# dt moved from the scan's stationary operand into its mask product

### Which function is being tuned?

```
CB[s, l]   = sum_n B[s, n] * C[l, n]              # one matrix for the group
M[s, l, h] = mask[s, l] * exp(sum of dA between s and l, for head h)
y[l, h, :] += sum_s CB[s, l] * M[s, l, h] * dt[s, h] * x[s, h, :]
```

### Which lines change?

`XD` is gone: GpSimd no longer multiplies x by `dt`, and the eight matmuls take x itself (`XT`) as stationary operand. VectorE's product of `EX` with `CBm` is made head by head, eight `scalar_tensor_tensor` passes over 128x128, each multiplying by the head's column of `dt` as well.

```diff
-        XD = reg(SCR + 3072, 512)
@@ TensorE
                 if step >= 2:
-                    pe.wait_ge(S("XD_ready"), nx + 1)
                     pe.wait_ge(S("masked"), 2 * nx + 2)
...
                         last = mm(P[7][64 * (h % 2):64 * (h % 2) + 64, 128 * (h // 2):128 * (h // 2) + 128],
-                                  XD[:, 64 * h:64 * h + 64], EX[nx % 3][:, 128 * h:128 * h + 128])
+                                  XT[:, c, 512 * g + 64 * h:512 * g + 64 * h + 64], EX[nx % 3][:, 128 * h:128 * h + 128])
@@ VectorE
-            def masked(nx, d):
+            def masked(nx, d, c, g):
...
-                mark(tt(x, x, over(8, CBm)), "masked")
+                for h in range(8):
+                    at = 32 * d + 8 * g + h
+                    ins = stt(x[:, h, :], x[:, h, :], dtt[:, c, at:at + 1], CBm)
+                    if h < 7:
+                        V(ins)
+                    else:
+                        mark(ins, "masked")
...
-                    masked(nx, SSD[i + 1][0])
+                    masked(nx, *(SSD[i + 1][q] for q in (0, 2, 3)))
@@ GpSimd
                 if step >= 2:
-                    if nx:
-                        pool.wait_ge(S("dg_done"), nx)
-                    mark(tt(XD.rearrange("p (h e) -> p h e", h=8), xg, heads(dtt[:, c, hs])), "XD_ready")
                     nx += 1
```

### Where does the old version spend its time?

One profiled execution on the slowest core, in us unless ns is written; L12 is line 12 of the kernel. 1 busy time (PEld: TensorE's weight loads), 2 busy tenths in 40 slices (PEclk: granted clock), 3 DMA queues, 4 the chain that ended last, 5 costly groups with the idle time before them and its releaser, 6 DMA issues.

```text
span 2733.5 us, 38631 instructions
## 1 busy us (share of the span) xinstructions
PE 2548.6 (93%) x15473; PEld 1529.2 (56%) x15473; DVE 886.8 (32%) x1611; ACT 540.2 (20%) x1083; POOL 380.5 (14%) x505
## 2 busy tenths in 40 slices
PE   7999998999999999899898789999999999899996
PEld 4446766886433334334233268787887787744442
DVE  3667277123111111111111135451012446422214
ACT  2221234102222112122121122321001323310001
POOL 2000355101101111101111100221110011000110
PEclk9999899999999999999999799999999999999998
DMA  7334553439999999999999961127443211589997
GB/s 263 123 125 158 199 167 102 152 125 393 419 419 419 419 420 420 419 420 419 420 420 419 420 233 64 62 68 277 149 136 134 101 55 62 226 329 423 423 423 302
DMA packets 170361, 733.10 MB, mean 268 GB/s; under 512 B 13940, under 2 KB 43280, under 8 KB 108608
## 3 DMA queue, kind: packets, MB, share of 16 engines
q1 hardware_dynamic: 163440, 712.03, 65.7%
q0 software_dynamic: 6336, 18.37, 1.8%
q10 hardware_dynamic: 400, 0.15, 0.0%
HBM read 717.66 MB, written 12.85 MB: 267 GB/s over the span
## 4 chain that ended last, share of the span: by engine, by line
PE 42%; SPq 8%; DMA 5%; DVE 2%; issue 1%; ACT 1%; POOL 0%; DVEq 0%; ACTq 0%; PEldq 0%; POOLq 0%
PE P L836 41%; SPq L761 8%; DMA R<-in_w_gate_up 2%; DVE R L1920 2%; DMA R<-in_moe_w_down 1%; DMA R<-in_w_down 1%; DMA R<-in_moe_w_up 1%; PE P L839 1%; DVE R L1926 0%; ACT R L2832 0%; SPq L726 0%; SPq L745 0%; ACT L2832 0%; ACT ea L2832 0%; DVE R L2713 0%
## 5 line engine op out<-in xcount | busy, mean ns | idle before, releaser
L836 PE MATMUL P<-R 128*32 128x256 f32 (+11 forms) x7652 | 1017.5, 429 | 87.2 <-DMA R<-in_w_down 29.3
L836 PEld LDWEIGHTS P<-R 128*64 128x64 f32 (+5 forms) x7652 | 504.4, 144 | 561.4 <-issue 392.1
L836 PE MATMUL P<-R,WS 128*128 128x256 f32 (+1 forms) x2144 | 567.3, 422 | 5.4 <-ACT R L2832 2.1
L2832 ACT ACTIVATE R<-P 128x512 f32<-128x512 f32 (+3 forms) x382 | 181.4, 480 | 1633.3 <-PE P L836 1343.4
L836 PEld LDWEIGHTS P<-R,WS 128*128 128x128 f32 x2144 | 406.1, 192 | 147.3 <-issue 99.8
L836 PE MATMUL P<-WS,R 128*32 128x256 f32 (+5 forms) x2712 | 405.7, 493 | 32.1 <-DMA WS<-in_w_gate_up 13.0
L836 PE MATMUL P<-xT,WS 128*128 128x256 f32 (+2 forms) x1728 | 399.3, 384 | 6.8 <-ACT xT L2832 3.5
L836 PEld LDWEIGHTS P<-xT,WS 128*128 128x128 f32 (+2 forms) x1728 | 317.0, 188 | 67.9 <-issue 18.2
L836 PEld LDWEIGHTS P<-WS,R 128*32 128x32 f32 (+2 forms) x2712 | 153.0, 132 | 248.7 <-issue 184.0
L1920 DVE TENSOR_TENSOR R<-P,R 128x512 f32<-128x512 f32 (+2 forms) x166 | 93.9, 579 | 508.6 <-PE P L836 453.9
L3415 POOL PARTITION_BROADCAST R<-R x180 | 120.9, 672 | 695.7 <-DMA R<-in_b_gate_up 341.8
(11 more groups left out here) (222 smaller groups left out, 916.4 us busy)
## 6 DMA issues: line engine op xcount, KB each, us to landing
R<-in_w_gate_up SPq DMA_DIRECT2D x167, 1024.0 KB, 26.4
WS<-in_w_gate_up SPq DMA_DIRECT2D x89, 1024.0 KB, 26.6
R<-in_w_down SPq DMA_DIRECT2D x85, 1024.0 KB, 26.5
WS<-in_w_in SPq DMA_DIRECT2D x60, 1024.0 KB, 7.7
WS<-in_w_down SPq DMA_DIRECT2D x43, 1024.0 KB, 26.6
R<-in_moe_w_gate SPq DMA_DIRECT2D x22, 1408.0 KB, 15.7
R<-in_moe_w_up SPq DMA_DIRECT2D x18, 1408.0 KB, 17.4
WS<-in_w_mod SPq DMA_DIRECT2D x24, 1024.0 KB, 7.6
```

Of the source, the lines that this page charges most:

```text
L836: return nc.tensor.matmul(out, lhsT, rhs, start=start, stop=stop, skip_group_check=True)
L2832: return nc.scalar.activation(out, in_, f, **kw)
```

### What were the times without the change?

| | |
|---|---|
| median of 3 runs | 2734.68 us (2731.29 to 2736.81) |
| profiled execution, own time | 2735.16 us |
| profiled execution, span | 2733.5 us |
| mean granted TensorE clock | 0.974 of full speed |
| TensorE busy (matmul) | 2548.6 us, 93% of the span |
| VectorE busy | 886.8 us, 32% |
| ScalarE busy | 540.2 us, 20% |
| GpSimd busy | 380.5 us, 14% |

### What happened to the run time?

Run time went up by 0.65%.

The changed kernel takes 2752.04 us (2749.2 to 2756.13, 5 runs) against 2734.82 us for the kernel before: a ratio of 1.0065, 95% interval 1.0054 to 1.0077, or 17.2 us slower. The profiled execution spans 2752.6 us against 2733.5.

What follows compares the result with a forecast made beforehand. TensorE was taken to set the scan's pace, with VectorE close behind; losses of 4 to 5, perhaps 1, and 2 to 3 us summed to about 8 us slower than 2734, so 2742 us, 2733 to 2755 eight times in ten.

Steps and rivals of the forecast that it cites:

- the mechanism that the forecast named: Scan, VectorE: the mask product in eight passes takes 1.35 us more for each of 16 steps, 22 us of VectorE time.
- three terms: Scan: 4 to 5 us lost in the later stretch, perhaps 1 in the earlier, 2 to 3 in the remaining seven steps.
- VectorE holds TensorE up in the scan, and the delay reaches the end: Later scan stretch: VectorE needs 41.8 us of 40, costing 4 to 5 us; TensorE stays full behind the scan.
- GpSimd's removed pass: Scan: 16 GpSimd passes at 1302 ns, about 21 us, not expected on the path because GpSimd is half idle.
- the pass: VectorE's mask product: eight 128x128 passes at about 291 ns and gaps of some 0.03 us, about 2.6 us against 1.23.
- Collisions may make the passes longer, and fewer GpSimd passes give some of that back; I set the two off against each other.: Scan, VectorE against GpSimd: longer passes from collisions and relief from fewer GpSimd passes cancel, so no time was added.
- idle time that was to take most of the longer product: Earlier scan stretch: four products add 5.4 us to VectorE's 29.5; 10.5 idle us take most, leaving perhaps 1 us.

### Why was the prediction right in direction and short in size?

The forecast was slower, 2742 us with a range of 2733 to 2755; measured were 2752.04 us, in the upper part of the range, with a loss of 17.2 us where 8 were the likeliest. The direction came by the mechanism that the forecast named, a longer mask product on VectorE; that the time stayed inside the range owes more to the range's width than to the sum, whose three terms, one for each part of the scan, were all too small.

**The main cause, as measured:** the mask product in eight short VectorE passes instead of one wide one. Put alone into the kernel before, with x times `dt` still made on GpSimd and still read by TensorE, it took 2756.22 us against 2734.17, the whole loss. In the changed kernel the product's VectorE time rose from 27.9 to 69.9 us: about 25 us are the passes' own (44.8 against 19.6 undisturbed), about 17 are collisions with GpSimd's passes (25.1 against 8.3).

**Right: VectorE holds TensorE up in the scan, and the delay reaches the end.** TensorE's waits for VectorE in the scan grew from 6.6 to 20.8 us, and the 17.6 us by which TensorE leaves the scan later are still 17.2 in the total.

**Right: GpSimd's removed pass was not what mattered.** TensorE's waits for GpSimd fell by 2.7 us only, and with that pass kept beside the eight short ones the time did not differ measurably from the change's.

**Mis-sized: the pass.** It was taken as 291 ns, like a plain product of 128x128. A pass that also multiplies by a column takes 350 ns undisturbed, so eight cost 3.06 us with their gaps, and 1.83 more than the wide pass's 1.23, not 1.35. That is 29 us in place of 22. Eight plain products, which do take 291 ns undisturbed, cost the kernel before 16.4 us, eight passes with a column of ones 22.0: the column was worth 5.6 us, and with plain passes the loss was still twice the forecast's 8.

**Failed: "Collisions may make the passes longer, and fewer GpSimd passes give some of that back; I set the two off against each other."** They don't cancel. The collisions on the mask product grew by 16.8 us, and the relief on VectorE's other passes was about 10.5. Nor did most of that relief come from fewer GpSimd passes: with all of them kept beside eight short passes it was 8.7 us. A wide pass is held up only at its start, by the GpSimd pass under way (it took 1.22 to 2.48 us), and then the next GpSimd pass waits for it. Eight short ones leave eight gaps, and a waiting GpSimd pass gets in at one after the other and holds the next short pass up: beside GpSimd passes of about 0.8, 0.8, 1.04 and 1.90 us stood VectorE passes of 0.70, 0.77, 1.09 and 1.94. The Trainium skill describes the lock on its page "SBUF — State Buffer", section "Summary: rules for kernel authors": where a VectorE instruction has two SBUF inputs and the GpSimd instruction reads SBUF, the second to issue is blocked until the first has finished. By these durations the trace agrees. With GpSimd's 16 longest passes moved to ScalarE the mean pass fell from 546 to 372 ns and the kernel from 2752.0 to 2743.1 us, while the same move in the kernel before made that one 7 us slower: the move alone gains nothing, so the gain goes with the collisions that it took away.

**Failed too: idle time that was to take most of the longer product.** The forecast let 8 of VectorE's 22 us reach the end: 2 to 3 in the scan's first seven output steps, 1 in the next four, where 10.5 idle us of VectorE were to take the rest, and 4 to 5 in the last five. Measured were 6.9, 3.2 and 7.5 us. Of VectorE's 31.5 us more, 17.2 arrived. With four wider passes VectorE was busy only 18.3 us longer, less than the forecast's 22, and the kernel still lost 9.8, more than its 8. An idle sum over a stretch didn't tell which waits of TensorE a longer product would lengthen.

**Left out: the clock.** The waits were not the whole price. In the scan TensorE's mean granted clock fell from 0.98 to 0.94 of full speed (0.83 in the stretch from 480 to 500 us), and the same matmuls kept it busy 5.5 us longer, beside 11.9 us more of standing idle.

What stays open: how much of the eight passes' own 25 us would reach the end if nothing collided. With GpSimd's long passes moved to ScalarE in both kernels, eight passes (2743.12 us) cost 1.2 us more than one wide pass (2741.97), which is within the measurement; but TensorE waited there 11 to 12 us for another product of GpSimd's, behind which a longer VectorE product can hide.

### What carries over to other kernels?

Splitting one wide VectorE pass into short ones costs more than the fixed time of each: beside a busy GpSimd the gaps let its passes in, so count the GpSimd passes that fall into the product's stretch and add their length, not a percentage. To fold a factor into a pass, look first for a form that keeps the pass wide; if it must be split, four passes cost about half of what eight did. Idle time summed over a stretch is no measure of what a longer pass costs: follow which engine waits for it, step by step. And work taken off an engine that was half idle need not pay: 16 GpSimd passes fewer gained nothing measurable here.

### What did the runs show of the hardware that was not expected?

- A `scalar_tensor_tensor` with a per-partition column takes 350 ns on 128x128 and 484 on 128x256; a plain two-input product takes 291 on 128x128, and a `scalar_tensor_tensor` with a constant in the column's place 424 on 128x256 (elsewhere in the kernel before). So the column costs about 60 ns a pass. On its page "VectorE: DVE Perf Modes", in the section on the TRN2 errata, the Trainium skill gives (N+151)/0.96 ns for a plain f32 addition of N elements in each partition. Worked out from it for N = 128, 290.6 ns is an estimate, which the 291 ns of the products here bear out.
- A short stop of TensorE can cost about twice itself. In the changed kernel a wait for `CBm` of 2.49 us is followed by 16 matmuls of 128x256 in 6.41 us, where the same 16 take 3.62 a few microseconds later (timeline of TensorE):

```profile
480.54 0.80 PE L835 MATMUL P<-R 128*128 128x128 f32 x2 [2.49 <-DVE small L1918]
481.13 6.41 PE L835 MATMUL P<-R,WS 128*128 128x256 f32 x16
...
489.49 3.62 PE L835 MATMUL P<-R,WS 128*128 128x256 f32 x16
```

The window from 480 to 500 us has a mean granted clock of 0.83 of 2.4 GHz. At the lower level of 1.2 GHz all 16 would take 7.24 us, an estimate as twice the 3.62, so most of them ran at that level. Not every stop is followed so: after one of 1.90 us at 437 us the next eight such matmuls took 1.89 us, as in the kernel before.
